# A state-space and attention layer on eight cores: the product of SSM gates and y moves from GpSimd to VectorE, and the order around it changes

## The edit

GpSimd no longer multiplies `gate_ssm` with y: VectorE does it in one instruction over 128 x 2048 float32. VectorE now makes only `gate(0)` and `gate(1)` before it reads the spread maxima and computes the scale; the multiplication and then `gate(2)` and `gate(3)` come behind that. TensorE runs `values(2)` and `values(3)` ahead of `gate_unit(1)` instead of behind it.

```diff
@@ TensorE
                 nc.tensor.matmul(bound_ps, self.cst[:, ONES:ONES + P], self.lone[:, :, :].rearrange("p n x -> p (n x)"),
                                  start=True, stop=True).then_inc(all_ready, 1)
-                gate_unit(1)
                 values(2)
                 values(3)
+                gate_unit(1)
                 self.spread_weights(pe, out_weights, 3, 4, out_top_ps)
                 for mo in range(2, 4):
                     gate_unit(mo)
@@ VectorE
                     last = nc.vector.tensor_scalar(self.lone[:, n, :], self.ident, bound[:, n:n + 1], None, MUL)
                 last.then_inc(top_ready, 1)
-                for n in range(4):
-                    gate(n)
+                gate(0)
+                gate(1)
                 v.wait_ge(all_ready, 1)
                 c.link(nc.vector.tensor_reduce(bounds[:, 0:3], bound_ps.rearrange("p (n x) -> p n x", x=P), AX, ALU.max))
                 tt(top[:, 1:2], bounds[:, 0:1], bounds[:, 1:2], MUL)
                 tt(top[:, 1:2], top[:, 1:2], bounds[:, 2:3], ALU.max)
                 self.power_and_scale(c, [top[:, x:x + 1] for x in range(5)], scale_ready)
+                nc.vector.tensor_tensor(self.gate_ssm[:, :, :], self.gate_ssm[:, :, :], y, MUL).then_inc(y_gated, 1)
+                gate(2)
+                gate(3)
@@ GpSimd
                 norm(3)
-                g.wait_ge(moved, len(uses))
-                g.wait_ge(y_ready, 4)
-                nc.gpsimd.tensor_tensor(self.gate_ssm[:, :, :], self.gate_ssm[:, :, :], y, MUL).then_inc(y_gated, 1)
                 for t in range(PAIRS):
```

## The program it belongs to

```python
z = _rmsnorm(h, norm_g[l]) @ w_in[l]
u, g_ssm, q, k, v, g_attn = jnp.split(z, SPLITS, axis=-1)
# _s5_branch ends with:
y = jax.nn.gelu(y)
y = y * jax.nn.sigmoid(y @ glu_w + glu_b)
...
y_ssm = _s5_branch(u, ...) * jax.nn.silu(g_ssm)
y_attn = _swa_branch(q, k, v, attn_sinks[l], rel_bias) * jax.nn.silu(g_attn)
h = h + jnp.concatenate([y_ssm, y_attn], axis=-1) @ w_out[l]
...
return _rmsnorm(h, final_norm_g)
```

## Baseline

| what | us |
|---|---|
| time, median of 3 runs | 496.98 (496.73 to 497.34) |
| time of the profiled execution | 498.15 |
| its span, slowest core (core 4) | 496.1 |
| spans of the other cores | 489.6 to 495.1 |
| VectorE writes `lone`, line 1808 | 4.07 (428.55 to 432.62) |
| TensorE spreads the maxima, line 1445, 2 records | 1.48 |
| `values(2)`, `values(3)`, line 1340 | 1.90 |
| last product, line 1366, from its start to the chain's step to VectorE | 448.01 to 479.27 |

### One profiled run, no edit

The page is one execution under the profiler, slowest core; times in us unless marked ns, Lnnn a source line. Parts: engine busy times, 40 slices in busy tenths (PEclk is TensorE's granted clock), DMA queues, the critical chain, the costliest instruction groups (busy, mean ns, idle before and its releaser), DMA issues. The chain is left out here.

```text
span 496.1 us, 5948 instructions; the slowest of 8 cores (489.6 to 496.1 us)
## 1 busy us (share of the span) xinstructions
PE 418.0 (84%) x2115; PEld 230.8 (47%) x2115; DVE 366.7 (74%) x594; ACT 253.8 (51%) x413; POOL 172.2 (35%) x173
## 2 busy tenths in 40 slices
PE   0298898888899999978849999799897997598994
PEld 0133343343455555544514474655585584144441
DVE  0466739988876879596899898895956978849552
ACT  3786579887644432422314556528124756837221
POOL 0001304721164263276859999280000033300000
PEclk9999999999899999997959999999768959699999
DMA  7998796765366222200079036242312324300061
GB/s 209 338 311 283 198 342 246 232 185 176 151 215 209 85 86 85 85 23 21 21 214 149 11 55 202 23 74 86 127 22 43 65 42 185 155 1 1 0 179 76
DMA packets 25333, 64.64 MB, mean 130 GB/s; under 512 B 14280, under 2 KB 16136, under 8 KB 19528
## 3 DMA queue, kind: packets, MB, share of 16 engines
q1 hardware_dynamic: 25304, 64.26, 43.5%
HBM read 58.20 MB, written 4.61 MB: 127 GB/s over the span
## 5 line engine op out<-in xcount | busy, mean ns | idle before, releaser
L881 PE MATMUL past_acc<-all_weights 128*128 128x512 f16 x448 | 134.8, 386 | 13.4 <-ACT past_u L449 8.1
L881 PE MATMUL past_acc<-all_weights,past_ring_lo 128*128 128x512 f16 x224 | 84.5, 382 | 0.7 <-DVE past_ring_lo L553 0.7
L1230 PE MATMUL own_acc<-all_weights 128*128 128x512 f16 x312 | 71.8, 389 | 7.6 <-PEq L270 7.2
L881 PEld LDWEIGHTS past_acc<-all_weights 128*128 128x128 f16 x448 | 44.0, 101 | 66.4 <-issue 12.3
L250 ACT ACTIVATE all_weights<-all_weights,all_gain_scaled 128x256 f16<-128x256 f32 (+1 forms) x64 | 31.9, 529 | 54.7 <-DVE all_weights L258 28.2
L258 DVE SCALAR_TENSOR_TENSOR all_weights<-all_weights,all_gain_scaled 128x256 f16<-128x256 f32 (+1 forms) x64 | 52.4, 865 | 6.9 <-ACT all_weights L250 6.7
L1230 PEld LDWEIGHTS own_acc<-all_weights 128*128 128x128 f16 x312 | 31.0, 101 | 45.2 <-issue 12.0
L424 ACT ACTIVATE past_tok<-past_tok 128x1024 f32<-128x1024 f32 x32 | 33.4, 1045 | 12.7 <-DMA past_tok<-in_x_tok 12.7
L881 PEld LDWEIGHTS past_acc<-all_weights,past_ring_lo 128*128 128x128 f16 x224 | 21.9, 98 | 27.7 <-DVE past_ring_lo L553 1.1
L1891 POOL TENSOR_TENSOR own_toeplitz<-own_toeplitz,own_m 128x1024 f32<-128x1024 f32 x4 | 8.0, 2008 | 74.9 <-DVE own_m L1700 74.9
L891 PE MATMUL past_v_ps<-past_u,past_powers 128*128 128x224 f32 x128 | 29.1, 362 | 5.5 <-DVE past_tok L690 5.3
(11 more groups left out here) (280 smaller groups left out, 828.8 us busy)
## 6 DMA issues: line engine op xcount, KB each, us to landing
past_tok<-in_x_tok SPq DMA_DIRECT2D x16, 1024.0 KB, 8.9
past_raw_two<-in_x_t SPq DMA_DIRECT2D x11, 1024.0 KB, 7.1
all_weights<-in_w SPq DMA_DIRECT2D x9, 1024.0 KB, 6.5
all_weights<-in_x_t SPq DMA_DIRECT2D x5, 1024.0 KB, 6.7
past_u<-rows SPq DMA_DIRECT2D x4, 768.0 KB, 8.3
all_weights<-in_w_out SPq DMA_DIRECT2D x1, 2560.0 KB, 10.5
own_cos<-in_x_own SPq DMA_DIRECT2D x4, 512.0 KB, 8.5
out<-own_sin SPq DMA_DIRECT2D x8, 256.0 KB, 2.1
```

The costliest lines, as they stand in the source:

```text
L881: last = nc.tensor.matmul(acc[:, t % 2, :], x[:, b % 2, k, at], w[:, k, :], start=m == 0, stop=m == len(steps) - 1)
L1230: last = nc.tensor.matmul(out, w[:, k, c0:c0 + P], x[:, k, :], start=m == 0, stop=m == last_step)
```

## Expected

Bound: hand-overs between VectorE, TensorE and ScalarE from 428.6 us to the last product at 448.01. Steps to 436.3 plus 5.8 us bring it 5.9 us sooner; with TensorE's queue, gain 4.5 to 6.1: 491.3 us, range 490.2 to 493.3.

## Measured

The kernel now needs 1.4% less time.

| | before | after |
|---|---|---|
| time, median, us | 497.16 (8 runs: 496.63 to 498.46, and one of 537.91) | 490.06 (8 runs, 488.85 to 491.29) |
| ratio after to before | | 0.986 (95% interval 0.9844 to 0.9877) |
| stretch from line 1790 to the last product, us, eight cores | 27.14 to 28.83 | 21.03 to 21.12 |
| from there to the end of the span, us, eight cores | 48.12 to 48.29, and 49.69 on core 5 | 48.13 to 48.16 |

The ratio is a gain of 7.0 us (0.014 of 497.16). It was forecast at 5.7 us, from 496.98 to 491.3, with 490.2 as the low end of the range; the measured median lies 0.14 us under that, and the eight runs after are 2.4 us apart.

A forecast was written before the change was run, and what follows sets the result against it.

The forecast's parts named there:

- The hold: Line 1808: without GpSimd's multiplication the three equal instructions, one of which took 3667 ns, were expected to end near 429.2 us.
- The price of the multiplication on VectorE: Multiplication between the scale and gates 2 and 3: four times a 512-column one, less overlap, about 2.3 us.
- Its sum: VectorE's steps from 429.75 to 436.3 us, where ScalarE's first attention half starts, before at 442.19: product 5.9 us sooner.
- TensorE's own queue: Gate units 1 to 3 end near 441 us if the clock rises soon after 429.75; product at 442 to 443.5.
- VectorE's chain: Maxima spread by 430.8 us, reduction and scale to 432.5, multiplication to 434.8, gates 2 and 3 to 436.3.
- One for one: Behind the last product's start at 448.01 us TensorE is busy without a gap; an earlier start moves the end equally.
- The new order: Ahead of the scale, the maxima no longer wait for gate unit 1, both values and two gates.
- The other side: TensorE's clock stays at 1.2 GHz, holding it until about 450.5 us; time 499.5 us; slower given 0.02.

## Afterwards

### Why the direction was right and the gain larger than forecast

**The main cause.** GpSimd's multiplication of the SSM gates with y (4.5 us) held VectorE at the first of three small writes of diagonal matrices, line 1808, for 3.67 us in place of 0.28. TensorE stood idle for 2.9 to 3.8 us behind it and went on at the lower clock. With nothing changed but a wait that starts GpSimd's multiplication after these writes, the stretch from line 1790 (the bound of y) to the last product fell from 27.9 us (median of eight cores, 27.14 to 28.83) to 22.4; the whole change brings it to 21.04. Of the fall on single cores (core 4 before with 27.45 us, core 0 with that wait with 22.38), 3.4 us are the hold; the other 1.7 us are the maxima and gate unit 1, which together took 5.2 us at the lower clock and 3.5 without the idle time. With the multiplication alone put back on GpSimd in the changed kernel, the write took 3.66 us again and the stretch 25.8 to 27.3 us.

**The hold: right.** The prediction expected the three writes to end 0.84 us behind the start of the reduction ahead of them (429.2 against 428.36) once GpSimd no longer multiplied. They end 0.87 to 0.88 us behind it on every core of the changed kernel. The hold is whole, not a sharing: on core 4 the write ended with GpSimd's instruction (432.22 against 432.14), while the two reductions in front of it, which fell in the same 4.5 us, kept 0.69 and 0.16 us. That agrees with the Trainium skill, "SBUF — State Buffer", section "Who interferes with whom": a `tensor_scalar` in its two-port mode and GpSimd take turns on one pair of ports for a whole instruction, the later one waits, and `tensor_reduce` on this chip never does. In which mode the write ran, the trace does not show. The gates read one operand from PSUM; four of their instructions took 1.41 us beside GpSimd (in the run that started it later) and without it, which agrees with the same section's rule that an instruction with at most one SBUF input, outside the two-port modes, does not contend.

**The price of the multiplication on VectorE: right.** Forecast 2.3 us from 512-column instructions, measured 2.27. The Trainium skill, "VectorE: DVE Perf Modes", section "The perf-mode tier table", has 2293 ns for a float32 `tensor_tensor` of 2048 elements; the trace agrees. Gates 2 and 3 were put at 1.5 us and took 1.41.

**The step that failed: the size of the gain, summed from one core of the kernel before.** The prediction counted from core 4, whose stretch was 27.45 us. Its sum put the start of the product 5.9 us sooner; it allowed 6.1 at best, took up to 1.6 us off that for TensorE's own queue, and settled on 5.7. Three terms of it were mis-sized.
First, the old stretch differs from core to core, since TensorE restarted at 1.2 GHz and the clock rose at a different point of gate unit 1. Two other cores of the kernel before, TensorE, core 2 and then core 5:
```profile
428.66 3.44 PE L1356 MATMUL own_acc<-past_q,all_weights 128*128 128x512 f16 x12
...
426.93 5.12 PE L1356 MATMUL own_acc<-past_q,all_weights 128*128 128x512 f16 x12
```
Gate unit 1 took 3.44 us on one and 5.12 on the other, and the stretches were 27.14 and 28.83 us; the median of all eight, 27.9, is 0.45 us above core 4.
Second, the deduction for TensorE's queue did not come. It hung on the clock rising soon after gate unit 0, and in the kernel before the clock had risen by then: on core 4 it is 1.00 from 429.5 us, 0.3 us ahead of that unit's end, and through the idle time.
```profile
429.50:432.60 3.10, 0.25 (x1) 0.00 (x0) 3.10 (x4) 2.99 (x5) 2.64 (x1) 1.00 0.00 0
```
It fell only behind that idle time, and the change takes the idle time away. The granted clock by stretch, the third number from the end of a row, on core 5 before (the maxima, gate unit 1, the values):
```profile
424.90:427.00 2.10, 1.51 (x3) 0.72 (x4) 1.86 (x7) 2.07 (x4) 0.06 (x1) 0.50 0.00 0
427.00:432.00 5.00, 5.00 (x15) 1.62 (x13) 0.00 (x0) 0.29 (x1) 0.00 (x0) 0.53 0.00 0
432.00:434.60 2.60, 2.60 (x24) 1.78 (x24) 1.39 (x4) 0.78 (x1) 0.00 (x0) 1.00 0.01 3
```
and on core 6 after (gate unit 0, the maxima with the values, gate unit 1):
```profile
422.90:427.20 4.30, 4.28 (x12) 1.45 (x12) 3.28 (x9) 4.27 (x5) 0.00 (x0) 0.63 0.44 176
427.20:430.30 3.10, 2.73 (x19) 1.36 (x18) 2.90 (x12) 3.01 (x3) 0.00 (x0) 1.00 0.00 0
430.30:433.10 2.80, 2.80 (x17) 1.47 (x15) 2.80 (x4) 2.43 (x4) 0.00 (x0) 1.00 0.01 3
```
After the change TensorE goes on with at most 0.4 us of idle time, and everything behind gate unit 0 runs at 2.4 GHz: the maxima 0.81 to 0.91 us, gate unit 1 2.76 us on all eight cores. On the core that ended last TensorE was done 1.06 us before it was wanted.
Third, VectorE's chain was put 0.5 us too long: by the sum the product comes 21.5 us behind line 1790 (436.3 + 5.8 - 420.56), and it came at 21.04. Of that, 0.3 us is the start of the reduction of the maxima (10.2 us behind line 1790 by the sum, 9.9 measured): it was made to wait for the maxima, with 0.7 to 1.3 us allowed for them, but they took 0.81 to 0.91, and VectorE's own gates 0 and 1 were what ended last ahead of it. The rest lies mostly in the multiplication: the gates follow 2.19 us behind its start, where 2.3 was allowed.
So the stretch fell by 27.9 - 21.04 = 6.9 us, against a forecast of 4.5 to 6.1: 5.9 by the sum, 0.45 more from the old stretch and 0.5 from VectorE's chain. The time fell by 7.0 us, and the median of 490.06 came out under the low end of 490.2.

**One for one: right on seven cores.** The prediction took the time behind the start of the last product as fixed. It was 48.12 to 48.29 us on seven cores before and 48.13 to 48.16 on all eight after. On core 5 before it was 49.69: TensorE had waited 2.32 us ahead of the product and its granted clock was 0.50 from 442.3 to 445.2 us. After the change that wait is 0.97 to 1.09 us, and no core showed such a start.

**The new order: right in sign, partly redundant.** The prediction credited reading the maxima early and putting the values first together. With one of them undone alone the stretch was 21.03 to 21.23 us (values behind gate unit 1) and 21.10 to 21.33 us (all gates first), under 0.1 us longer at the median; with both undone and the multiplication on VectorE it was 23.7 us. With the multiplication on GpSimd, where the hold lasts, the new order gave 2.0 us (27.9 to 25.9, medians). When the gates come late, the multiplication fills the wait for gate unit 1; when they come early, the multiplication runs beside ScalarE.

**The other side: did not happen.** The prediction's way to a slower kernel was a TensorE clock that stays at 1.2 GHz through three gate units (499.5 us). On two cores gate unit 0 did take 5.10 and 5.11 us, nearly all of it at 1.2 GHz, but the clock rose 0.3 us ahead of its end and was 1.00 from there to the last product on all eight.

### What to carry to other kernels

Look for a small VectorE instruction that takes many times its siblings' time: compare the minimum and the maximum of one line, and see which GpSimd instruction ends where it ends. Price such a hold with what follows it, TensorE's restart at the lower clock too, and take the old length from all cores, not from the one that the profile shows first. Before moving the work to the engine on the critical path, try to start it a little later: here 1.8 us later alone gave 5.5 of 6.9 us. And look at the wait ahead of the next big product too: with the multiplication moved and the old order kept, TensorE waited 3.6 us there, five of eight cores ran the first part of the product at the lower clock, and 4.2 us won in the stretch became 2.5 at the end.

### What the runs showed of the hardware that was not expected

After nearly the same idle time (3.31 and 3.33 us) gate unit 1, with the same instructions, took 3.44 us on one core and 5.12 us on another of the same execution: where the clock rises differs from core to core. Where it falls differs too: with the multiplication moved and the old order kept, all eight cores waited 3.62 to 3.66 us ahead of the last product, and three of them kept 1.00 while five fell to 0.50 at its start or up to 0.6 us behind it. And GpSimd's multiplication took 4.5 us whether it held VectorE (4.53, 4.52) or ran beside its gates (4.55): all of the cost of the collision fell on VectorE, which came second.
